# Value weights and features of the second block split behind the first block's last output product

### What is the reference?

```python
mixed = jnp.einsum('bse,ed->bsd', jnp.concatenate([a, p], axis=-1), w_out[l])
x = x + rmsnorm(mixed, post_norm_g[l])            # end of the first block

h = rms_norm(x, pre_norm_w)                       # second block
proj = h @ w_in
hy_in, hy_gate, sg_u, sg_v, sg_gate = jnp.split(proj, [...], axis=-1)
vf = sg_v.astype(jnp.float32).reshape(B, L, N_HEADS_B, HEAD_DIM_B)
mu = jnp.mean(vf, axis=-1, keepdims=True)
var = jnp.mean(jnp.square(vf - mu), axis=-1, keepdims=True)
vn = (vf - mu) * lax.rsqrt(var + EPS) * ...
```

### Which lines change?

Both stages now stand in one program part, so no engine waits for the others between them. Ahead of the last tile's norm, VectorE evicts the turned tile 14, splits the first quarter of the value weights and features 0 to 3, and the second quarter; the other two quarters are split behind the last residual sum. TensorE computes the first four value tiles right behind the turn of tile 14, and turns tile 15 after them. The eviction of tile 15 and its store stand at the fourth value step. The first half's value weights (2 MB) are copied inside DRAM earlier, during the first projection, and loaded straight into `WVL`. Buffers are placed so that both stages' live data do not overlap, with waits on the first block's stores where they do; the PSUM banks of the value tiles take another order. The calls for the parts are passed in as functions. Lines that only move are left out, and indentation is not shown as a change.

```diff
-def first_block(nc, A, M, WOH, WOL, FH, FL, PS, x1_d, h1_d, h2_d):
+def first_block(nc, ctx, A, M, WOH, WOL, FH, FL, PS, kept, x1_d, h1_d, h2_d, wv_d):
...
-        GA = region(8192, 4, S)
+    GA = region(0, 4, S)
...
-        block = ctx.enter_context(nc.Block())
...
-        @block.sync
-        def _(sp):
+    def first_sync(sp, ahead_of_last, behind_mix, behind_stores):
...
+            if j == 12:
+                sp.dma_start(wv_d, A["w_in_2"][:, 5120:5120 + TC]).then_inc(wv_copied, 16)
...
-            for i in range(NT + 2):
+        for i in range(NT):
+            if i == NT - 1:
+                sp.wait_ge(fl_done, NT)
+                sp.wait_ge(wv_copied, 16)
+                ahead_of_last()
...
+        sp.wait_ge(mix_done, NT)
+        behind_mix()
+        features_stored(NT - 2)
+        sp.wait_ge(x1_done, NT)
+        sp.dma_start(x1r[NT - 1], X1[:, (NT - 1) % 2]).then_inc(x1_stored[(NT - 1) % 2], 16)
+        behind_stores()
...
-            for b in range(2):
-                sp.wait_ge(x1_stored[b], 16 * NT // 2)
-            sp.wait_ge(ht_stored, 16 * NT)
-            sp.wait_ge(h1_stored, 32)
...
             for i in range(NT):
                 s.wait_ge(mix_done, i + 1)
+            if i == NT - 1:
+                ahead_of_square()
...
+            if i == NT - 1:
+                behind_square()
                 s.wait_ge(x1_done, i + 1)
...
             v.wait_ge(gp1_in, 16)
             for i in range(NT):
                 b = i % 2
+            if i == NT - 1:
+                features_out(v, i - 1)
+                ahead_of_last()
                 v.wait_ge(mrstd_done, i + 1)
...
-                if i:
-                    features_out(i - 1)
+            if i == NT - 1:
+                behind_last()
+            elif i:
+                features_out(v, i - 1)
                 first_layer_work(3)
...
-            features_out(NT - 1)
...
-            transposes(NT - 1, 4, HS[:, (NT - 1) % 2], hs_done, h2_done, hs_transposed)
+    def last_features_turned(t):
+
+        transposes(t, NT - 1, 4, HS[:, (NT - 1) % 2], hs_done, h2_done, hs_transposed)
...
+            def sv_bank(s):
+
+                return (0, 1, 4, 5, 2, 3)[s] if s < 6 else 2 + (s + 2) % 6
...
-                values_load(0)
-                tokens(0)
-                values_load(1)
-                tokens(1)
+                def ahead_of_last():
+                    for q in range(4):
+                        sp.dma_start(WVL[:, 2 * q:2 * q + 2].bitcast(F32), wv_d.rearrange("(k p) e -> p k e", p=P)[:, 2 * q:2 * q + 2]).then_inc(wv_in[q], 16)
+                        if q < 2:
+                            tokens(q)
+
+                def behind_mix():
                 for i in (2, 3):
-                    values_load(i)
                     tokens(i)
-                for i in (4, 5):
+
+                def behind_stores():
+                    for i in (4, 5, 6, 7):
                     tokens(i)
...
+                    if s == 3:
+                        first.features_stored(sp)
+                        sp.wait_ge(first.h1_stored, 32)
+                        for r in range(4):
+                            row_load(sp, r)
+                    if s >= 1 and s + 9 < NT:
+                        tokens(s + 9)
...
                 def features_high(i):
                     s_.wait_ge(hh_in[i % 4], 16 * (i // 4 + 1))
-                    s_.activation(HH[:, i], HL[:, i].bitcast(F32), ACT.Copy).then_inc(high_done, 1)
+                    if i == 4:
+                        s_.wait_ge(first.h1_done, 1)
+                    elif i == 8:
+                        s_.wait_ge(first.h1_stored, 32)
+                        s_.wait_ge(first.hs_transposed, NT)
+                    elif i == 12:
+                        s_.wait_ge(first.ht_stored, 16 * NT)
+                    s_.activation(HX[:, high_at(i)], raw(i), ACT.Copy).then_inc(high_done, 1)
 
-                for c in range(4):
+                def ahead_of_square():
+                    values_high(0)
+                    features_high(0)
+                    features_high(1)
+
+                def behind_square():
+                    features_high(2)
+                    features_high(3)
+                    for c in range(1, 4):
                     values_high(c)
-                    features_high(c)
-                features_high(4)
...
-                for c in range(4):
-                    values_low(c)
-                    features_low(c)
+                def first_split():
+                    values_low(0)
+                    for i in range(4):
+                        features_low(i)
+                    values_low(1)
+
+                def values_split():
+                    values_low(2)
+                    values_low(3)
+
+                first.vector(v, first_split, values_split)
...
                     if s + 4 < NT:
                         features_low(s + 4)
+                    if s == 3:
+                        first.features_out(v)
...
-                        if s >= 6:
+                        if s < 2:
+                            t.wait_ge(first.x1_done, NT - 1)
+                        elif s < 4:
+                            t.wait_ge(first.h2_done, NT - 1)
+                        elif s < 6:
+                            t.wait_ge(first.x1_done, NT)
+                        elif s < 8:
+                            t.wait_ge(vn_done, 4 * (s - 3))
+                        elif s < 10:
+                            t.wait_ge(first.h2_done, NT)
+                        else:
                             t.wait_ge(vn_done, 4 * (s - 5))
...
+                first.tensor(t)
                 four_values(0)
+                first.features_turned(t)
                 for s in (4, 5):
                     values(s)
```

More of the change, by code:

```diff
@@ L32 @@
 WOH_AT = 16384
+WOL_AT = 8192
 def region_of(M, base, *dims):
@@ L949, in sem @@
             return ctx.enter_context(nc.semaphore(name))
+        self.row1_in = [sem("row1_in%d" % i) for i in range(4)]
         self.first_in = sem("first_in")
@@ L1120, in first_layer, with second_inputs @@
     return count[0]
-def second_inputs(nc, A, PS, behind, CC, HP, kept, h1_d, h2_d, vn_d, bi_d, u_d, gx_d, yb_d):
+def second_inputs(nc, A, PS, first, first_ctx, CC, HP, kept, h1_d, h2_d, vn_d, bi_d, u_d, gx_d, yb_d, wv_d):
     with ExitStack() as outer:
@@ L1127, in sem, with high_at, low_at, raw @@
             return outer.enter_context(nc.semaphore(name))
-        def sbuf(ctx, name, shape, dtype):
-            return ctx.enter_context(nc.sbuf_tensor(name, [P] + shape, dtype))
-        HH = sbuf(outer, "HH", [NT, KD, P], F32R)
-        HL = sbuf(outer, "HL", [NT, KD, P], F32R)
-        MF = sbuf(outer, "MF", [8688], F32)
+        WVL = on_top(nc, "WVL", [KD, TC], F32R)
+        CN = [CC[:, 0:TC], placed(nc, "CN", 4096, [TC], F32)[:, :]]
+        WVH = placed(nc, "WVH", 4608, [KD, TC], F32R)
+        HX = placed(nc, "HX", 8704, [2 * NT, KD, P], F32R)
+        MF = placed(nc, "MF", 41920, [8688], F32)
+        WH = placed(nc, "WH2", 4608, [2, KD, P], F32R)
+        WL = placed(nc, "WL2", 6656, [2, KD, P], F32R)
+        MB = on_top(nc, "MB", [4608], F32)
+        HR = region_of(HP, 0, 2, KD, P)
+        def high_at(i):
+            return 8 * (i // 4) + i % 4 + (4 if i >= 4 else 0)
+        def low_at(i):
+            return 8 * (i // 4) + i % 4 + (0 if i >= 4 else 4)
+        def raw(i):
+            return HR[:, i] if i < 2 else HX[:, low_at(i)].bitcast(F32)
         def region(base, *dims):
@@ L1210, in second_inputs @@
         with ExitStack() as ctx:
-            WVH = sbuf(ctx, "WVH", [KD, TC], F32R)
-            WVL = sbuf(ctx, "WVL", [KD, TC], F32R)
-            CN = [CC[:, 0:TC], sbuf(ctx, "CN", [TC], F32)[:, :]]
             const_in = sem("c2_in")
             bias_in = sem("bias2_in")
+            wv_in = [sem("wv_in%d" % i) for i in range(4)]
             hh_in = [sem("hh_in%d" % i) for i in range(4)]
@@ L1234, in values_load @@
                     half, q = c // 4, c % 4
-                    if c >= 2:
+                    if c >= 6:
                         sp.wait_ge(wl_done, c - 1)
@@ L1242, in tokens @@
                         sp.wait_ge(hh_in[i % 4], 16 * (i // 4))
-                    sp.dma_start(HL[:, i].rearrange("p k t -> p (k t)").bitcast(F32), h2_d[i]).then_inc(hh_in[i % 4], 16)
-                values_load(0)
-                tokens(0)
-                values_load(1)
-                tokens(1)
-                for i in (2, 3):
-                    values_load(i)
-                    tokens(i)
-                for i in (4, 5):
-                    tokens(i)
-                for half in range(2):
-                    p = slice(HID * half, HID * half + HID)
-                    sp.dma_start(W2[p, 0], A["filt_w2_2"]).then_inc(const_in, 16)
-                    sp.dma_start(W3[p], A["filt_w3_2"]).then_inc(const_in, 16)
-                    sp.dma_start(VEC3[p], A["filt_vec3"]).then_inc(const_in, 16)
```

(129 more changed lines are left out.)

1308 lines of the change are left out of this document (657 added, 651 removed).

### What did one profiled run look like?

One profiled execution on the slowest core, in us unless ns is written; L12 is line 12 of the kernel. 1 busy time (PEld: TensorE's weight loads), 2 busy tenths in 40 slices (PEclk: granted clock), 3 DMA queues, 4 the chain that ended last, 5 costly groups with the idle time before them and its releaser, 6 DMA issues. The chain is left out here.

```text
span 3242.3 us, 32964 instructions
## 1 busy us (share of the span) xinstructions
PE 3027.5 (93%) x12866; PEld 2183.4 (67%) x12866; DVE 2547.5 (79%) x2789; ACT 814.2 (25%) x1370; POOL 342.3 (11%) x458
## 2 busy tenths in 40 slices
PE   8999999889969999999999999999898898789999
PEld 4444445557757778878788888777565565577887
DVE  7889999898986759999999999994577878752221
ACT  3000000784324220000111111111362644621110
POOL 2212120002333430000000000000000100000000
PEclk9999999999989999999999999999999999979999
DMA  6675452203447445665545454431222231343331
GB/s 207 187 187 151 130 149 52 111 1 101 143 147 234 124 124 151 175 165 156 156 137 142 140 134 139 138 94 39 96 93 72 100 126 39 134 162 104 104 99 44
DMA packets 211075, 404.29 MB, mean 125 GB/s; under 512 B 20992, under 2 KB 134312, under 8 KB 203048
## 3 DMA queue, kind: packets, MB, share of 16 engines
q1 hardware_dynamic: 188216, 322.48, 33.0%
q0 software_dynamic: 21552, 71.32, 8.3%
q10 hardware_dynamic: 1152, 8.39, 0.7%
HBM read 322.43 MB, written 83.88 MB: 125 GB/s over the span
## 5 line engine op out<-in xcount | busy, mean ns | idle before, releaser
L1704 PE MATMUL PS<-HH,WH 128*128 128x512 f32 x1536 | 605.0, 394 | 31.0 <-DVE WL L1591 13.0
L1706 PE MATMUL PS<-HH,WL 128*128 128x512 f32 x1536 | 605.9, 394 | 0.0
L1705 PE MATMUL PS<-HL,WH 128*128 128x512 f32 x1536 | 604.4, 393 | 0.0
L824 PE MATMUL PS<-M 128*128 128x512 f32 x1088 | 471.5, 595 | 6.7 <-DVE M L621 5.5
L824 PEld LDWEIGHTS PS<-M 128*128 128x128 f32 x1088 | 207.3, 191 | 270.7 <-issue 263.1
L1704 PEld LDWEIGHTS PS<-HH,WH 128*128 128x128 f32 x1536 | 290.4, 189 | 102.0 <-issue 13.6
L1705 PEld LDWEIGHTS PS<-HL,WH 128*128 128x128 f32 x1536 | 290.6, 189 | 64.8
L1706 PEld LDWEIGHTS PS<-HH,WL 128*128 128x128 f32 x1536 | 290.3, 189 | 61.9
L119 DVE SCALAR_TENSOR_TENSOR HP<-MF,HP 128x1024 f32<-128x1024 f32 x252 | 323.4, 1283 | 8.0
L119 DVE SCALAR_TENSOR_TENSOR M<-M 128x1024 f32<-128x1024 f32 x160 | 205.6, 1285 | 26.9 <-DMA M<-c_feat 21.4
L2438 PE MATMUL PS<-WH,YH 128*128 128x512 f32 x512 | 201.0, 393 | 14.4 <-DVE WL L2409 9.2
(11 more groups left out here) (219 smaller groups left out, 5101.2 us busy)
## 6 DMA issues: line engine op xcount, KB each, us to landing
MF<-h_scratch SPq DMA_DIRECT2D x380, 256.0 KB, 4.3
M<-c_feat POOLq DMA_DIRECT2D x186, 256.0 KB, 4.5
MF<-w_in SPq DMA_DIRECT2D x56, 512.0 KB, 4.8
M<-u_scratch SPq DMA_DIRECT2D x16, 1024.0 KB, 4.7
M<-c_decay POOLq DMA_DIRECT2D x48, 256.0 KB, 2.9
M<-x SPq DMA_DIRECT2D x18, 512.0 KB, 4.1
M<-w_in SPq DMA_DIRECT2D x18, 512.0 KB, 5.8
x_scratch<-M SPq DMA_DIRECT2D x16, 512.0 KB, 5.0
```

The source lines that it names most:

```text
L824: ins = t.matmul(ps[:, c, :], wt[:, k], HT[:, k, TC * c:TC * c + TC], start=(k == 0), stop=(k == KD - 1))
L1704: t.matmul(dst, wh, hh, start=(k == 0), stop=False)
L1705: t.matmul(dst, wh, hl, start=False, stop=False)
L1706: ins = t.matmul(dst, wl, hh, start=False, stop=(k == KD - 1))
```

### How long did it take before?

| | us |
|---|---|
| median of three runs | 3236.55 |
| lowest, highest | 3232.92, 3246.25 |
| time of the profiled execution | 3244.38 |
| its span | 3242.3 |
| TensorE busy | 3027.5 (93%) |
| VectorE busy | 2547.5 (79%) |
| ScalarE busy | 814.2 (25%) |
| TensorE's mean granted clock | 0.972 of full |

### Faster or slower?

Change in run time: -0.43%.

The changed kernel takes 3224.58 us (3221.87 to 3227.63, 6 runs) against 3238.72 us (3232.92 to 3246.25, 6 runs) for the kernel before: a ratio of 0.9957, 95% interval 0.9946 to 0.9968, some 14 us less. 29 us less had been forecast.

A forecast was written before the change was run, and what follows sets the result against it. TensorE's order was taken to set the time where the change acts: the first four value tiles and last turn end at 976 instead of 1005.3, about 29 us less, all kept. Forecast 3207 us, range 3199 to 3219.

The forecast's parts named there:

- The start of the value tiles: At the seam, behind VectorE's queue: first value matmul near 950.1, four tiles done by 975, 976 with the last turn.
- The 3 us added for a fallen clock: First four value tiles: 3 us on top of 21.9 us for ninety-six matmuls, for a clock fallen by then.
- VectorE's step there is 3.7 us against TensorE's 5.5, so it catches up: Value steps: the rest of the filter layer, 7 us of VectorE, moves beside the matmuls and VectorE makes it up.
- TensorE's 136 of 141 busy microseconds: After the seam: TensorE stays full, 136.13 of 141 us busy, given as the reason that the gain is kept.
- Nothing later gives it back: After the first four value tiles: the gain of about 29 us lasts to the end, since TensorE stays full.
- strongest way to the other side: Sync queue holds last stores, filter rows and feature loads in one order; a stall of the old hole's size, 3240 us.

### Why the prediction of 3207 us was wrong

**The cause of the outcome.** The change does close most of the hole at the seam between the two stages (TensorE stood idle there for 10.86 and 19.96 us, and now for 7.16) and brings the value stage forward by 28.6 us, but 15.9 us of it are lost again in the first half of the value stage. The stretch that grew runs from VectorE's first value statistics to its first split of the weights for the second set of value columns: 76.6 us before, 92.4 us now, with 60.3 and 61.8 us of VectorE work. In it VectorE now waits for ScalarE's copy of the next feature tile, which stands behind late stores and is made a step later than before, and never for TensorE; at its end TensorE waits 17.32 us for VectorE, where it waited 4.87. With the loads spread and ScalarE's copy one step earlier this stretch is back at 76.6 us, and the kernel takes 3212.0 us, where the kernel before took 3243.3 in the same round, a ratio of 0.9912 or 28.5 us (22 to 35) less than before. That is the forecast gain, and it shows where half of it had gone.

**The start of the value tiles: right.** The prediction followed VectorE's queue (filter work, eviction of the turned tile, one weight split, one feature split) and put the first value matmul at 950.1 and the last turn, behind the four tiles, at 975. They came at 952.34 and 976.49, with TensorE's previous turn 1.1 us later than in the trace before and 1.27 us more of a wait for a store ahead of the eviction. The 3 us added for a fallen clock were roughly right: the four tiles took 24.2 us where 21.9 had been reckoned at full clock, and the granted clock was 0.91 from 953 to 977, where 1.00 is full.

**"VectorE's step there is 3.7 us against TensorE's 5.5, so it catches up": this step failed.** The forecast took VectorE to be the faster engine throughout the value stage, so that nothing that delays it would matter. The 3.7 us came from steps 0 to 5 of the kernel before, where ScalarE's copy was ready a step ahead and no filter work is in the step. It does catch up there: in the kernel before, VectorE waited for TensorE at steps 7 and 8, 1.29 and 1.91 us. But in steps 8 to 14 the filter work makes a step of VectorE 5.0 to 6.4 us long even before the change, about TensorE's pace or above it (7.2 to 7.8 us in steps 8 to 11 after it), and TensorE already waited 4.87 us for the weight split at the end. So what VectorE lost ahead of and in these steps was not made up within the stretch. TensorE's 136 of 141 busy microseconds hid this.

The Trainium skill says, in "Perfetto Trace Analysis", section "Identifying the Most-Contended Engine", to find the bottleneck engine by occupancy, and adds that for TensorE matmul busy time is not a good measure of how close it is to roofline, its peak rate, and that the share of its weight loads is one to use instead. From 1001 to 1078 us of the kernel before, matmuls fill 73.3 of 77 us, weight loads 58.9 and VectorE's work 60.3. By matmul time TensorE is far ahead; by weight loads VectorE is level with it, and that is nearer to what the waits show.

**"Nothing later gives it back": this step failed.** Two things did; the prediction had the first only as its strongest way to the other side, and the second not at all.

- Stores behind loads. The constants, features and weights for the second set of columns used to land mostly while VectorE waited for the first value tile. Now the first value tile is there sooner, and its store of 256 KB is issued behind 3.5 MB of loads on the same queue and lands after 9.5 us, against 2.1 us in quiet. A second such store stands behind 2 MB of filter rows. ScalarE waits 7.81 and 7.55 us for the two, VectorE behind it 7.74 and 6.20 us. With nothing changed but the loads of filter rows and later weights spread over the steps, the stretch fell by 8.8 us and the kernel took 3218.7 us, a ratio of 0.9933. The Trainium skill's "DMA: Bandwidth & Descriptors", section "Queues, rings and completion order", states that on each DMA engine the descriptors of one queue are consumed in ring order; the 9.5 us of this store agree with that.
- The copy one step later. ScalarE now makes VectorE's input in the step in which it is used and not one before, 1.3 us of waiting each time. In steps 1, 2, 4 and 5 this takes the place of a wait of 1.2 us for GpSimd; in steps 8 to 11, where filter work covers GpSimd, it is 1.3 us each, 5.2 in sum. With nothing changed but the copy one step earlier the stretch fell by 11.1 us and the kernel took 3218.3 us, a ratio of 0.9929, as the same slack also covers a part of the late stores. Put into the kernel before, the later copy lengthened the stretch by 4.3 us and made the kernel 6 us (3 to 10) slower.

The two edits overlap: 8.8 and 11.1 us alone, 15.9 us together.

**The strongest way to the other side** was named as the sync queue with stores, rows and loads in one order. This was the right place and the wrong size: it was priced as a stall as large as the whole old hole, for 3240 us, and given almost no weight in the range. The trace of the kernel before held the parts of a price: the loads that its sync queue issued from 986 to 997 us, ahead of the first store, and steps of VectorE with no slack against TensorE. The stall that came is 15.9 us of the stretch, shared with the later copy, about half of the old hole's 30.8.

**What the order of the last turn is worth.** In the changed kernel TensorE computes four value tiles ahead of the last turn. With the turn of tile 15 put ahead of the four value tiles, TensorE waited 18.68 us for it and the kernel took 3235.4 us, a ratio of 0.9985 (0.9976 to 0.9995). So most of the gain that is left, 0.28 of 0.43%, hangs on letting value tiles run ahead of the last turn, not on joining the program parts as such.

**What stays open.** The spans of the profiled executions differ by 19.4 us and the medians by 14.1; the stage behind the value tiles begins 15.0 us earlier (1173.9 and 1158.9). How much of the rest is the spread of the kernel before, 3232.92 to 3246.25, these runs don't tell. The copy of 2 MB inside DRAM was not tried alone; the turn of tile 14, the last one ahead of the seam, comes 1.1 us later than before, but it starts at 942.96 and 945.79 us in the two executions without that copy and between 943.84 and 945.80 us in the five with it, so whether the copy costs anything is not shown. How much of the late stores is the order in the queue and how much the load on the DMA engines (the queue's share was 1.02 from 977 to 989 us) was not told apart either.

### What carries over to other kernels?

When a stage is to start earlier, list what used to happen in the hole ahead of it: loads that landed there will now share the queue with the stage's first stores, and a store that frees one of two buffers can stop an engine further down the chain: here ScalarE, then VectorE, then TensorE. Issue what is needed late (here weights for a step 15) late, and keep the copy that another engine splits one step ahead of its use. Before counting on a full engine to carry a gain to the end, look at who waits for whom at the end of the stage: here a single wait of 4.9 us behind 73 busy microseconds was the sign that VectorE came last there.

### What did the runs show that was not expected?

- A 256 KB store took 9.5 us from issue to landing behind some 3.5 MB of loads, and 2.1 us in quiet, with the DMA engines' queue share at 1.02 in the crowd and 0.39 in quiet.
- A later start gave back part of itself: 12.9 us later at the first statistics were 6.9 us at the weight split, since the loads had landed by then.
- One step of lead in a ScalarE copy was worth 11.1 us of the stretch where the late stores stood, but 4.3 us in the kernel before, where they did not.
